# Second table's rows 22 slots behind their dot products, and diagonals made three slots ahead

### What does this kernel compute?

```python
def _peer(h, wq, k1, k2, u_tab, v_tab):            # per block of 128 tokens
    qh = (tb @ wq).reshape(PEER_BLOCK, PEER_HEADS, 2, PEER_DKEY)      # 8 heads
    s1 = jnp.einsum('thd,kd->thk', qh[:, :, 0], k1)
    s2 = jnp.einsum('thd,kd->thk', qh[:, :, 1], k2)
    v1, i1 = lax.top_k(s1, PEER_TOPK)              # 16 of 128
    v2, i2 = lax.top_k(s2, PEER_TOPK)
    cand = v1[..., :, None] + v2[..., None, :]
    cidx = i1[..., :, None] * PEER_NKEYS + i2[..., None, :]
    sc, j = lax.top_k(cand, PEER_TOPK)             # 16 of 256
    e = jnp.take_along_axis(cidx, j, axis=-1)      # rows of both tables (16384 x 1024)
    gate = jax.nn.softmax(sc, axis=-1)
    act = jax.nn.gelu(jnp.einsum('thkd,td->thk', u_tab[e], tb), approximate=False)
    return jnp.einsum('thk,thkd->td', gate * act, v_tab[e])
```

### What was edited?

Two constants are new, LAG = 22 and AHEAD = 3. GpSimd issues the v row of slot s - 22 beside the u row of slot s (s - 16 before), TensorE multiplies it in the slot of the same number, and ScalarE makes the diagonal of row s - 22 + 3 in slot s. The residual update of a tile, one softmax and the point at which the next mixer's side work may begin move back by six slots each; the retrieval has six slots more at its end. The rings keep their 8 places each, and there are still 8 diagonals.

```diff
--- before.py
+++ after.py
@@ -30,6 +30,8 @@
 NK = 128
 TOPK = 16
 RING = 8
+LAG = 22
+AHEAD = 3
 NEG = -3.0e38
 WCH = 256
 ADA_C = 24
@@ -1093,14 +1095,14 @@
                 nc.gpsimd.indirect_dma_start(ring[:, m % RING, :], None, tab(l, which),
                                              bass.IndirectOffsetOnAxis(idx[:, g % 4, k:k + 1], 0)).then_inc(land[m % RING], 16)
 
-            for n in range(steps + 1):
+            for slot in range(steps * TOPK + LAG):
+                n, k = divmod(slot, TOPK)
                 if n < steps:
-                    nc.gpsimd.wait_ge(idx_ready, BASE[l] + n + 1)
-                for k in range(TOPK):
-                    if n < steps:
-                        gather(n, k, 0)
-                    if n:
-                        gather(n - 1, k, 1)
+                    if k == 0:
+                        nc.gpsimd.wait_ge(idx_ready, BASE[l] + n + 1)
+                    gather(n, k, 0)
+                if slot >= LAG:
+                    gather(*divmod(slot - LAG, TOPK), 1)
 
         def dve_route(dv, l, n):
 
@@ -1207,7 +1209,7 @@
                                                    accum_out=act16[:, g % 2, k_:k_ + 1]).then_inc(u_read, 1)
                     if k_ == 0 and n:
                         weights(n - 1)
-                    if k_ == 1 and n > HEADS and n % HEADS == 1:
+                    if k_ == LAG - TOPK and n > HEADS and n % HEADS == 1:
                         residual(n // HEADS - 1)
                     if k_ >= 2:
                         next(ahead, None)
@@ -1216,7 +1218,7 @@
                             pass
                     yield
             weights(steps - 1)
-            for k_ in range(TOPK):
+            for k_ in range(LAG):
                 yield
             residual(steps // HEADS - 1)
             nc.vector.wait_ge(r_ready.sem, r_ready.made)
@@ -1242,41 +1244,39 @@
 
             softmax(0)
             softmax(1)
-            for n in range(steps + 1):
+            for slot in range(steps * TOPK + LAG):
+                n, k_ = divmod(slot, TOPK)
                 g = BASE[l] + n
-                for k_ in range(TOPK):
-                    if n:
-                        diagonal(n - 1, k_)
-                    if k_ == 1 and 1 <= n and n + 1 < steps:
-                        softmax(n + 1)
-                    if k_ < TOPK - 1:
-                        yield
-                if n < steps:
+                m = slot - LAG + AHEAD
+                if 0 <= m < steps * TOPK:
+                    diagonal(*divmod(m, TOPK))
+                if k_ == LAG - TOPK + 1 and 1 <= n and n + 1 < steps:
+                    softmax(n + 1)
+                if k_ == TOPK - 1 and n < steps:
                     nc.scalar.wait_ge(u_read, (g + 1) * TOPK)
                     nc.scalar.activation(gel16[:, g % 2, :], act16[:, g % 2, :], ACT.Gelu).then_inc(gelu_done, 1)
                 yield
 
         def pe_peer(l):
             steps = len(STEPS[l])
-            for n in range(steps + 1):
-                for k_ in range(TOPK):
-                    if k_ == 1 and n + 2 < steps:
-                        pe_keyscores(l, n + 2)
-                    if n:
-                        g = BASE[l] + n - 1
-                        m = g * TOPK + k_
-                        i, h = (n - 1) // HEADS, (n - 1) % HEADS
-                        yb = ybank[(TILE0[l] + i) % len(ybank)]
-                        if h == 0 and k_ == 0 and i >= len(ybank):
-                            nc.tensor.wait_ge(y_free, TILE0[l] + 2 * l + i + 1 - len(ybank))
-                        nc.tensor.wait_ge(v_land[m % RING], 16 * (m // RING + 1))
-                        nc.tensor.wait_ge(diag_done, m + 1)
-                        for half in range(2):
-                            last = nc.tensor.matmul(yb[half][:, :], diag[:, m % DIAG, :],
-                                                    vring[:, m % RING, half * 512:(half + 1) * 512],
-                                                    start=(h == 0 and k_ == 0), stop=(h == HEADS - 1 and k_ == TOPK - 1))
-                        last.then_inc(v_read, 1)
-                    yield
+            for slot in range(steps * TOPK + LAG):
+                n, k_ = divmod(slot, TOPK)
+                if k_ == 1 and n + 2 < steps:
+                    pe_keyscores(l, n + 2)
+                if slot >= LAG:
+                    m = BASE[l] * TOPK + slot - LAG
+                    i, row = divmod(slot - LAG, HEADS * TOPK)
+                    yb = ybank[(TILE0[l] + i) % len(ybank)]
+                    if row == 0 and i >= len(ybank):
+                        nc.tensor.wait_ge(y_free, TILE0[l] + 2 * l + i + 1 - len(ybank))
+                    nc.tensor.wait_ge(v_land[m % RING], 16 * (m // RING + 1))
+                    nc.tensor.wait_ge(diag_done, m + 1)
+                    for half in range(2):
+                        last = nc.tensor.matmul(yb[half][:, :], diag[:, m % DIAG, :],
+                                                vring[:, m % RING, half * 512:(half + 1) * 512],
+                                                start=(row == 0), stop=(row == HEADS * TOPK - 1))
+                    last.then_inc(v_read, 1)
+                yield
             nc.tensor.wait_ge(y_free, TILE0[l] + 2 * l + steps // HEADS)
 
 
@@ -2173,7 +2173,7 @@
 
 
         RATE = 1.35
-        CTX_DONE = CTX_TILES * HEADS * TOPK + TOPK + 2
+        CTX_DONE = CTX_TILES * HEADS * TOPK + LAG + 2
 
         def ada_jobs(ns, turned):
```

### What did one profiled run look like?

How to read it: one execution, slowest core, us unless ns; L and a number is a source line. 1 busy time by engine, 2 the same in 40 slices (tenths; PEclk the granted TensorE clock), 3 DMA queues, 4 the chain that set the end, 5 groups by cost and what they waited for, 6 DMA issues and landing times.

```text
span 3196.8 us, 29763 instructions
## 1 busy us (share of the span) xinstructions
PE 2658.8 (83%) x9660; PEld 1506.8 (47%) x9660; DVE 1961.4 (61%) x4719; ACT 735.9 (23%) x1759; POOL 1789.7 (56%) x1631
## 2 busy tenths in 40 slices
PE   8888787899899999899888888985776867777777
PEld 4557453355455433355445453864665622222223
DVE  1335556877665565567888874456754756666653
ACT  2221212233121211232322222321321221222121
POOL 1003567777776776667766655003210777777775
PEclk9999999999999999999999999997887999999999
DMA  7345999999999999989988878310003899999998
GB/s 302 132 139 195 345 344 328 352 368 354 387 400 406 404 411 413 411 329 348 350 295 293 291 275 307 106 53 1 1 27 145 323 352 406 409 409 366 388 405 330
DMA packets 244822, 951.05 MB, mean 297 GB/s; under 512 B 28544, under 2 KB 28992, under 8 KB 228672
## 3 DMA queue, kind: packets, MB, share of 16 engines
q0 software_dynamic: 223472, 809.16, 67.0%
q1 hardware_dynamic: 21200, 140.01, 11.4%
HBM read 947.91 MB, written 1.15 MB: 297 GB/s over the span
## 4 chain that ended last, share of the span: by engine, by line
PE 50%; DVE 14%; DMA 13%; POOL 11%; issue 7%; ACT 4%; SPq 0%; DVEq 0%; POOLq 0%; ACTq 0%
PE bank L1275 23%; DMA big<-in_peer_v_dram,big 12%; POOL big L1093 11%; PE bank L1492 4%; PE bank L388 4%; PE bank L970 4%; PE bank L515 3%; DVE big L1205 2%; PE bank L902 2%; ACT big L1241 1%; PE bank L2119 1%; PE bank L1731 1%; PE bank L776 1%; DVE big L1820 1%; PE bank L1744 1%
## 5 line engine op out<-in xcount | busy, mean ns | idle before, releaser
L1275 PE MATMUL bank<-big 128*128 128x512 f32 x3072 | 1467.0, 615 | 315.2 <-DMA big<-in_peer_v_dram,big 156.2
L1205 DVE SCALAR_TENSOR_TENSOR big<-big 128x1024 f32<-128x1024 f32 x768 | 934.4, 1220 | 433.7 <-DMA big<-in_peer_u_dram,big 424.9
L1093 POOL DMA_INDIRECT big<-in_peer_u_dram,big x768 | 845.0, 1100 | 474.8 <-issue 225.6
L1093 POOL DMA_INDIRECT big<-in_peer_v_dram,big x768 | 858.4, 1118 | 397.8 <-PE bank L1275 233.8
L1275 PEld LDWEIGHTS bank<-big 128*128 128x128 f32 x3072 | 552.6, 193 | 1078.4 <-issue 685.5
L1241 ACT ACTIVATE big<-fix,big 128x128 f32<-128x128 f32 x768 | 265.8, 394 | 436.8 <-PE bank L1275 358.6
L1918 POOL TENSOR_TENSOR big<-big 128x512 f32<-128x512 f32 x20 | 31.4, 1571 | 296.7 <-ACT big L1776 250.4
L388 PE MATMUL bank<-big,cs 128*2 128x256 f32 x768 | 179.6, 389 | 17.7 <-DMA big<-in_wstream_dram 12.8
L970 PE MATMUL bank<-big 128*128 128x256 f32 x768 | 173.3, 385 | 1.7 <-ACT big L2160 1.0
L970 PEld LDWEIGHTS bank<-big 128*128 128x128 f32 x768 | 147.8, 193 | 29.7 <-issue 10.1
L1492 PE MATMUL bank<-big 128*128 128x256 f32 x640 | 147.6, 385 | 5.8 <-ACT big L1567 5.8
(11 more groups left out here) (330 smaller groups left out, 2802.7 us busy)
## 6 DMA issues: line engine op xcount, KB each, us to landing
big<-in_wstream_dram SPq DMA_DIRECT2D x124, 1024.0 KB, 8.0
big<-in_peer_u_dram,big POOLq DMA_INDIRECT x768, 6.6
big<-in_peer_v_dram,big POOLq DMA_INDIRECT x768, 6.6
big<-mods_scratch POOLq DMA_DIRECT2D x7, 512.0 KB, 5.1
big<-mods_scratch SPq DMA_DIRECT2D x5, 512.0 KB, 16.5
big<-in_c_dn_dram SPq DMA_DIRECT2D x1, 1216.0 KB, 13.0
R<-in_ctx_in_dram SPq DMA_DIRECT2D x1, 1024.0 KB, 9.6
R<-in_x_dram SPq DMA_DIRECT2D x1, 1024.0 KB, 7.8
```

Of the source, the lines that this page charges most:

```text
L1093: nc.gpsimd.indirect_dma_start(ring[:, m % RING, :], None, tab(l, which), bass.IndirectOffsetOnAxis(idx[:, g % 4, k:k + 1], 0)).then_inc(l ...
L1205: nc.vector.scalar_tensor_tensor(out=uring[:, m % RING, :], in0=uring[:, m % RING, :], scalar=1.0, in1=hts[t // 2 if l == 0 else 0][:, t % ...
L1275: last = nc.tensor.matmul(yb[half][:, :], diag[:, m % DIAG, :], vring[:, m % RING, half * 512:(half + 1) * 512], start=(h == 0 and k_ == 0 ...
```

### How long did it take before?

| | before |
|---|---|
| median of the runs | 3184.08 us |
| the profiled execution's own time | 3198.64 us |
| span of the profiled execution | 3196.8 us |
| TensorE busy with matmuls | 2658.8 us (83%) |
| VectorE busy | 1961.4 us (61%) |
| ScalarE busy | 735.9 us (23%) |
| GpSimd busy | 1789.7 us (56%) |
| mean DMA rate | 297 GB/s |

### What happened to the run time?

Run time went down by 2.5%.

The changed kernel takes 3110.16 us (median of six runs, 3106.05 to 3114.65) beside 3188.84 us for the kernel before (six runs, 3181.47 to 3199.71): the ratio is 0.9753, with a 95% interval of 0.9723 to 0.9782. The profiled execution took 3114.24 us, its span is 3112.4 us. The fastest executions of the two lie 3181.47 - 3106.05 = 75.4 us apart.

The account below looks back on a forecast made before the run. It took transfers to bind in the first layer's middle and the second layer, and TensorE's waits for diagonals to cost time in the first layer's outer stretches. 3184 - 55 + 8 = 3137 us, range 3090 to 3175 us.

Parts of the forecast that it names:

- The main cause: First layer's outer stretches: TensorE waits while ScalarE evicts, then makes the diagonal; about 1.1 us lost per three slots of 10 us.
- Part of the wait came back as a wait for rows: First layer's outer stretches: of 91 us of waits removed, part returns as waits for rows; 60 per cent, 55 us, kept.
- the base of those 60 per cent: First layer's two outer stretches: waits of 50.0 and 41.4 us for diagonals, 91 us of both kinds in all.
- the rule: Middle of the first layer's retrieval: transfers bind at share 1.02, 406 GB/s, so waits for diagonals there are worth nothing.
- The six extra slots take the step's weights off the path: Retrieval: with six slots more, a step's first diagonal no longer waits for that step's weights; counted within the 91 us.
- The second layer's waits for diagonals, priced at nothing: Second layer: transfers bind at share 1.03, 409 GB/s, 2.56 us a slot, so 14.4 us of waits are worth nothing.
- The charge for the ends of the second layer: Second layer's start and end: the longer distance costs 4 us plus about 4 us, 8 us in all.

### Why was the prediction right on the cause and too low on the gain?

The forecast was 3137 us, 47 us less than the 3184 us it started from; the medians of six runs each, 3188.84 and 3110.16 us, are 78.7 us apart. Distance is the number of slots by which the second table's rows follow the first table's (16 before, 22 now); head start is the number of slots by which ScalarE makes a diagonal ahead of its use (0 before, 3 now). A side job is a piece of the first layer's other work, woven between the slots.

**The main cause, which the forecast named, is shown.** It said that ScalarE, in order, first evicted a side job and then made the diagonal that TensorE needed next, and that diagonals made ahead take this off TensorE's path. With diagonals made in the slot of their use and the distance of 22 slots kept, the kernel took 3185.42 us, ratio 0.9984 (0.9962 to 1.0006), the same as before; with diagonals one slot ahead at 17 slots it took 3100.53 us, ratio 0.9736. Where a tile's 128 x 128 diagonal stands in ScalarE's program order makes the gain, and the distance is only what permits it: a diagonal needs the weights of its step, which exist 16 slots after the step's first row. Over the first layer's retrieval TensorE waited 124.9 us for diagonals before and nothing after, and a round of three rows and one side job fell from 9.97 to 8.82 us. The gain repeats from kernel to kernel: the second layer's first gather started at 2480.9 us (before) and 2478.5 us (the distance alone), and between 2395.8 and 2407.9 us in the four kernels with diagonals made ahead in the first layer.

**Not named by the forecast: the eviction of a side job is not the only instruction in the way.** The two longest of the 110 waits, 10.7 and 7.9 us, stand behind the gelu, which ScalarE takes in the same order and which itself waits for VectorE's dot products. The shorter of the two in the kernel before (start us, us, instruction, what it waited for):

```profile
602.76 0.22 ACT L1256 ACTIVATE big<-big 128x16 f32<-128x16 f32 x1 [6.65 <-DVE big L1205]
604.25 0.40 ACT L1241 ACTIVATE big<-fix,big 128x128 f32<-128x128 f32 x1 [1.28 <-DVE big L1177]
604.80 2.04 PE L1275 MATMUL bank<-big 128*128 128x512 f32 x2 [7.89 <-ACT big L1241]
```

With the distance of 22 slots and diagonals in their own slot the 1.28 us for the weights are gone, but the diagonal still stands behind the gelu, and so TensorE still waits there. With three slots of head start neither wait is left. So the order is the cause here too. The forecast had named the step's weights for such waits, and the distance as what removes them; the distance took away little of them, 10.7 to 9.5 and 7.9 to 6.7 us.

The Trainium skill, in "PSUM — Partial Sum Buffer", section "Engine vs sequencer instructions", says that ScalarE's queue is a strict FIFO and that matmuls start and complete in program order. The trace agrees: in the kernel before, the diagonal (0.30 us) begins only after the eviction (0.38 us) that waited for the side job's matmuls.

**Part of the wait came back as a wait for rows: right, with luck in the size.** The forecast kept 60 per cent of the waits for diagonals as gain and gave no row for that share. In the first layer TensorE's waits for second-table rows rose from 21.7 to 74.7 us, and its waits before the products with the diagonals fell by 75.3 us in all, which is 60 per cent of 124.9 us. The second layer's first gather starts 74.3 us earlier, so this reached the time. In the parts the share is another: between 320 and 900 us TensorE waited 50.0 us for diagonals before, and its idle time before these products fell by 62.1 - 39.6 = 22.5 us, which is 45 per cent.

**The term that was mis-sized: the base of those 60 per cent.** The forecast took 50.0 and 41.4 us of waits from the two outer stretches of the first layer's retrieval and gave the middle one, 900 to 1480 us, nothing for its 33.6 us, because the transfers bind there; the basis was one window, 1000 to 1200 us, at a share of 1.02 and 406 GB/s. The whole stretch isn't like that window. In the kernel before these two windows follow it closely (length, busy us of PE, PEld, DVE, ACT, POOL; clock, DMA share, GB/s):

```profile
1200.00:1400.00 200.00, 179.04 (x566) 80.21 (x564) 112.99 (x303) 38.87 (x98) 125.52 (x111) 0.95 0.99 391
1400.00:1600.00 200.00, 176.67 (x595) 103.43 (x596) 159.78 (x371) 65.20 (x148) 145.07 (x123) 0.97 0.94 348
```

and in the changed kernel they run at 407 and 366 GB/s:

```profile
1200.00:1400.00 200.00, 188.66 (x628) 93.97 (x627) 130.66 (x343) 56.37 (x133) 136.76 (x118) 0.97 1.02 407
1400.00:1600.00 200.00, 179.90 (x652) 104.24 (x651) 181.55 (x411) 58.62 (x140) 157.01 (x133) 0.96 0.97 366
```

The ends of the four tiles tell where the head start paid. The first read of a tile's sums, with the distance of 22 slots in both, comes at 759.0, 1162.5, 1597.5 and 1980.5 us with diagonals made in the slot of their use and at 728.9, 1128.2, 1535.8 and 1908.9 us with them three slots ahead: the gain grows by 30.1, 4.2, 27.4 and 9.9 us. In the second tile the rule held. In the third, 317 of whose 435 us lie in the middle stretch, 27.4 us were there to be had; in the kernel before, TensorE waits 29.8 us for diagonals between 1160 and 1600 us, 17.8 us of them before 1480 us. With the whole 124.9 us at 60 per cent the term would have been 75 us, and the sum 3184 - 75 + 8 = 3117 us.

**The six extra slots take the step's weights off the path: true, and worth nothing.** With the distance alone the waits for diagonals fell from 147.0 to 112.8 us over the whole span, from 22.1 to 2.4 us in the second layer, but the waits for rows rose from 156.2 to 191.7 us, and the time stayed the same.

**The second layer's waits for diagonals, priced at nothing: right, but not shown to be so for the reason given.** With the second layer put back to 16 slots and diagonals in their own slot, TensorE waited 22.0 us for diagonals there, and from its first gather to the end the layer took 694.7 us, beside 705.8 us with the whole change and 2.4 us of such waits. The forecast said that the transfers bind, at a share of 1.03 and 409 GB/s. But GpSimd's queue has no slack either: in the kernel before, each of the gathers between 2560 and 3140 us starts 0.303 to 0.306 us after the end of the one before it, and never later. Where a slot takes 2.56 us, the two gathers take 1.013 and 0.938 us, and with twice 0.305 us that is 2.56 us. A wait for a free place in the rings, which full transfer engines would bring, does not show in these gaps. So the pace there is that of GpSimd's issue, and TensorE's waits are worth nothing whichever of the two would bind next.

**The charge for the ends of the second layer: right in kind, somewhat high.** The forecast had 8 us. The traces show 20.4 us more of stretches with one table alone and 15.4 us less of the rest: 5.0 us. With the second layer put back to 16 slots and diagonals in their own slot the kernel took 3105.43 us, 4.7 us under the whole change, which is within the scatter of the runs. The distance seems to cost something in the first layer too: with 17 slots and one slot of head start the kernel took 3100.53 us, 9.6 us less than the whole change, and the second layer's first gather was 10.8 us earlier. Whether that is the distance or the larger head start was not separated.

**What stays open.** 74.3 - 5.0 = 69.3 us are accounted for, and the medians are 78.7 us apart. The other 9.4 us are put down to the second layer, where executions of the same instructions took 694.7 and 715.9 us; the two fastest runs are 75.4 us apart. What makes these 21 us is told in the last section. That the kernel before falls into the longer course more often than the changed one was not shown: of the traces, the kernel before and the one with the distance alone have it (715.9 and 718.2 us), the four others do not (694.7 to 705.8 us), and one of these four has the same second layer as the kernel before.

### What carries over to other kernels?

Where a helper engine serves two streams in program order, look in the chain for the consumer waiting on a short instruction of the helper that stands behind another one, which itself waits for the consumer: one slot of head start for the short one took away all but 10.3 of 147.0 us of waits here, where 0.9 us of helper work per round had cost 1.15 us. Give the distance only what the head start needs: six slots more cost 5.0 us net at the two ends of one layer by the traces. Before a stretch is written off as bound by transfers, read the GB/s of all its windows, not of the best one, and look whether the engine that issues them ever waits.

### What was not expected of the hardware?

- The time of a gather on GpSimd is not fixed. In the second layer the same instructions ran at 368 GB/s or at 405 to 409 GB/s for 120 us or more. At 368 GB/s GpSimd binds: second-table gathers of the kernel before took 1.287 us on average in 2880 to 3000 us, first-table ones 0.938 us, and with 0.30 us before each of the two a slot needs 2.83 us in place of 2.56. In 2680 to 2840 us the second-table gathers took 1.013 us. The groups of the kernel before in the slower stretch:

```profile
L1093 POOL DMA_INDIRECT big<-in_peer_v_dram,big x43 | 55.4, 1287 | 13.1 <-PE bank L1275 9.2 <-issue 4.0
...
L1093 POOL DMA_INDIRECT big<-in_peer_u_dram,big x42 | 39.4, 938 | 12.8 <-issue 12.8
```

- What stretches a gather is the dot product that VectorE is running when the gather starts. Gathers and a dot product of the kernel before, in order of time:

```profile
2890.31 0.93 POOL L1093 DMA_INDIRECT big<-in_peer_u_dram,big  x1 [0.30 <-issue]
2890.74 1.22 DVE L1205 SCALAR_TENSOR_TENSOR big<-big 128x1024 f32<-128x1024 f32 x1 [0.72 <-DMA big<-in_peer_u_dram,big]
2891.55 1.23 POOL L1093 DMA_INDIRECT big<-in_peer_v_dram,big  x1 [0.31 <-PE bank L1275]
```

  The first gather starts while VectorE is idle and takes 0.93 us, although a dot product begins during it. The second starts with 2891.96 - 2891.55 = 0.41 us of the dot product to go and takes 0.41 + 0.82 us. So it goes throughout: in the second layer of the changed kernel all 240 gathers that start while VectorE is idle take at most 0.947 us, and all 226 that start with more than 0.15 us of a dot product to go take that rest and 0.80 to 0.83 us more. The dot product itself stays between 1.16 and 1.30 us.

  This makes the two courses. Between 2880 and 3000 us of the kernel before, every second-table gather started during a dot product, with 0.46 us of it to go on average, and no first-table gather did. In the kernel whose second layer alone was put back to 16 slots and diagonals in their own slot, at 405 GB/s, every first-table gather did, with 0.23 us to go, and no second-table one. The mean gathers of a slot are 1.071 + 0.995 us in 2560 to 3140 us of the kernel before and 0.948 + 1.031 us in 2487 to 3050 us of the other: 0.087 us a slot, an estimated 21 us over the 240 slots with both tables, which is the whole difference of 715.9 and 694.7 us.

  The Trainium skill, in "SBUF — State Buffer", section "Who interferes with whom", says that a VectorE instruction with two SBUF inputs contends with a GpSimd instruction that reads SBUF, and that the port pair they share is an exclusive lock. The dot product has two such inputs, and a gather takes its row numbers from SBUF; the traces agree with that rule in the figures above. No run moved the dot products away from the gathers, so this is read from the traces' timing and not shown by a change, and what starts one course or the other stays open.
- The same 12 matmuls took 5.39 us in the chain after a wait and 5.15 us when they followed the side job's directly: besides the wait, 0.24 us a round went with it.
